# A hybrid decoder layer in one launch: half-block choice of experts, a second set of slots for the folds' weights, and a copy of turned probabilities moved to the vector engine

## What was changed

Three things. The folds' chunks go through six slots, three in `wbuf` and three in the space where the gathered rows go later. The choice of experts is done for four heads at a time: the first half's 64 indices, and its gates, are released before the second half's are worked out, with `LEAD` at 16 and the pieces of the second half at odd pairs 1 to 27 of their own block, those of a block's first half at even pairs 30 to 56 of the block before (in its last 16 pairs where the block begins a group). The copy of the second part of a head's turned probabilities (only there with more than four blocks of keys, that is in groups 2 and 3) goes from ScalarE, at the end of a step, to VectorE, at the head of the following step, before its row work. In `topk` every operation after the part shown has half the heads.

```diff
+HHALF = PHEADS // 2
+LEAD = 16
...
-LEAD = 24
...
+FRING = 6
+FOLD_RING = sum(n % FRING < WRING for n in range(FOLD_CHUNKS))
...
+        fbuf = at("fbuf", r0 + 40, [P, FRING - WRING, WCHUNK])
...
+        def fold_chunk(n):
+            return wbuf[:, n % FRING, :] if n % FRING < WRING else fbuf[:, n % FRING - WRING, :]
+
+        def fold_in(n):
+            return w_in[n % FRING] if n % FRING < WRING else f_in[n % FRING - WRING]
...
-                    load_chunk(2 * n + q, folds[kind][2 * part + q], WCHUNK)
+                    no = 2 * n + q
+                    if no >= FRING:
+                        sp.wait_ge(bank_set, FOLD_LAST[no - FRING] + 1)
+                    sp.dma_start(fold_chunk(no), folds[kind][2 * part + q]).then_inc(fold_in(no), 16)
...
-                if k == 0:
-                    pool.wait_ge(idx_set, b + 1)
+                if k % (EXPERTS // 2) == 0:
+                    pool.wait_ge(idx_set, n // (EXPERTS // 2) + 1)
...
-                    if p < PAIRS and at_pair == 0:
-                        act.wait_ge(gate_in, b + 1)
-                        act.activation(gate[:, b % 2, :], gate[:, b % 2, :], ACT.Exp).then_inc(gate_exp, 1)
...
-                def turned(i, part):
-                    n, first = key_blocks(g, i) * P, part * HALFC
-                    if first >= n:
-                        return
-                    j, m = g * HH + i, min(n - first, HALFC)
-                    act.wait_ge(turn_set, TURNS[j] + part + 1)
-                    if i >= 2 and part == 0:
+                def turned(i):
+                    j, m = g * HH + i, min(key_blocks(g, i) * P, HALFC)
+                    act.wait_ge(turn_set, TURNS[j] + 1)
+                    if i >= 2:
                         act.wait_ge(weigh_set, j - 1)
-                    act.copy(probT[:, i % 2, first:first + m], ps[:, 4, 0:m]).then_inc(pt_set, 1)
+                    act.copy(probT[:, i % 2, 0:m], ps[:, 4, 0:m]).then_inc(pt_set, 1)
...
-                        turned(i - 3, 0)
+                        turned(i - 3)
                     if 1 <= i < HH + 1:
                         exps(i - 1)
-                    if 3 <= i < HH + 3:
-                        turned(i - 3, 1)
...
-                        chunk_in(pe, 2 * n + q)
-                    chunks = [chunk(2 * n + q) for q in range(2)]
+                        pe.wait_ge(fold_in(2 * n + q), 16 * ((2 * n + q) // FRING + 1))
+                    chunks = [fold_chunk(2 * n + q) for q in range(2)]
...
-            def topk(b):
-
-                emptied(dve, b // HB, "ps", b % HB * 4 + 3)
-                psc, steps_t, picks_t = scores_s[:, b % HB], steps[b % HB], picks[b % HB]
-                for part in range(4):
-                    sets = range(4 * part, 4 * part + 4)
-                    for s in sets:
-                        dve.max(best_v[:, s, 0:8], psc[:, s, :])
+            def topk(b, half):
+
+                emptied(dve, b // HB, "ps", b % HB * 4 + 2 * half + 1)
+                psc, steps_t, picks_t = scores_s[:, b % HB], steps[b % HB][:, half], picks[b % HB][:, half]
+                sets = [(c, hd) for c in range(2) for hd in range(HHALF)]
+                for part in range(2):
+                    some = sets[4 * part:4 * part + 4]
+
+                    def scores(c, hd):
+                        return psc[:, c * PHEADS + half * HHALF + hd, :]
+
+                    for c, hd in some:
+                        dve.max(best_v[:, c * HHALF + hd, 0:8], scores(c, hd))
                     dve.drain()
                     yield
-                    for s in sets:
-                        dve.max_index(best_i[:, s, 0:8], best_v[:, s, 0:8], psc[:, s, :])
-                        dve.match_replace(rest[:, s % 8, :], best_v[:, s, 0:8], psc[:, s, :], LOWEST)
-                    dve.drain()
-                    for s in sets:
-                        dve.max(best_v[:, s, 8:16], rest[:, s % 8, :])
+                    for c, hd in some:
+                        n = c * HHALF + hd
+                        dve.max_index(best_i[:, n, 0:8], best_v[:, n, 0:8], scores(c, hd))
+                        dve.match_replace(rest[:, n, :], best_v[:, n, 0:8], scores(c, hd), LOWEST)
                     dve.drain()
                     yield
-                    for s in sets:
-                        dve.max_index(best_i[:, s, 8:16], best_v[:, s, 8:16], rest[:, s % 8, :])
+                    for c, hd in some:
+                        dve.max(best_v[:, c * HHALF + hd, 8:16], rest[:, c * HHALF + hd, :])
+                    dve.drain()
+                    for c, hd in some:
+                        n = c * HHALF + hd
+                        dve.max_index(best_i[:, n, 8:16], best_v[:, n, 8:16], rest[:, n, :])
+                    yield
...
-                dve.tensor_copy(idx[:, b % 2, :], sel_f[:, 0, :]).then_inc(idx_set, 1)
+                dve.tensor_copy(idx[:, b % 2, halves(half)], sel_f[:, 0, :]).then_inc(idx_set, 1)
...
-                    yield from topk(b)
-                    yield "block"
+                    for half in range(2):
+                        yield from topk(b, half)
+                        yield "half"
 
             def row_work():
 
                 chosen = choices()
                 done = [0]
 
-                def piece():
-                    if next(chosen, None) == "block":
+                def piece(upto):
+                    if done[0] < upto and next(chosen, None) == "half":
                         done[0] += 1
 
                 for p in range(-LEAD, PAIRS + 5):
                     b, at_pair = p // BLOCK_PAIRS, p % BLOCK_PAIRS
-                    if at_pair >= BLOCK_PAIRS - LEAD and (b + 1) % HB == 0 and b + 1 < BLOCKS and done[0] < b + 2:
-                        piece()
-                    if 2 <= at_pair < BLOCK_PAIRS - 6 and at_pair % 3 == 2 and p > 0 and (b + 1) % HB and done[0] < b + 2:
-                        piece()
-                    if p < PAIRS and at_pair == 0:
-                        assert p < 0 or done[0] >= b + 1
+                    if p >= 0 and at_pair < 28 and at_pair % 2:
+                        piece(2 * b + 2)
+                    if b + 1 < BLOCKS and (b + 1) % HB and 30 <= at_pair < 58 and at_pair % 2 == 0:
+                        piece(2 * b + 3)
+                    if b + 1 < BLOCKS and (b + 1) % HB == 0 and at_pair >= BLOCK_PAIRS - LEAD:
+                        piece(2 * b + 3)
+                    if 0 <= p < PAIRS and at_pair in (0, 30):
+                        assert done[0] >= 2 * b + 1 + at_pair // 30
...
+                def turned(i):
+                    j, n = g * HH + i, key_blocks(g, i) * P
+                    if n > HALFC:
+                        dve.wait_ge(turn_set, TURNS[j] + 2)
+                        dve.tensor_copy(probT[:, i % 2, HALFC:n], ps[:, 4, 0:n - HALFC]).then_inc(pt_set, 1)
+
                 for i in range(HH + 4):
+                    if i >= 4:
+                        turned(i - 4)
                     take(work, ROOM["head"])
```

More of the change, by code:

```diff
@@ L99 @@
 FOLD_CHUNKS = 2 * len(FOLDS)
+FRING = 6
+FOLD_RING = sum(n % FRING < WRING for n in range(FOLD_CHUNKS))
+assert FOLD_RING % WRING == 0
 def bank_jobs():
@@ L144, with fold_last_jobs @@
 COUNT = [EMPTIER[:n + 1].count(who) for n, who in enumerate(EMPTIER)]
-def chunk_last_jobs():
+def fold_last_jobs():
     last = []
@@ L152, in chunk_last_jobs @@
         last += [JOB["m", kind, (2 if kind == "kv" else 8) * (part + 1) - 1]] * 2
+    return last
+FOLD_LAST = fold_last_jobs()
+def chunk_last_jobs():
+    last = [job for n, job in enumerate(FOLD_LAST) if n % FRING < WRING]
     for g in range(NG):
@@ L171, in chunk_arrivals @@
     there, counts = [0] * WRING, []
-    for no in range(FOLD_CHUNKS + NG * CHUNKS):
-        c = (no - FOLD_CHUNKS) % CHUNKS
-        there[no % WRING] += 0 if no >= FOLD_CHUNKS and C_HEAD <= c < C_O else 16
+    for no in range(FOLD_RING + NG * CHUNKS):
+        c = (no - FOLD_RING) % CHUNKS
+        there[no % WRING] += 0 if no >= FOLD_RING and C_HEAD <= c < C_O else 16
         counts.append(there[no % WRING])
@@ L272, in layer_kernel @@
         hn = own("hn", [P, 3, D])
-        steps = [at(f"steps{s}", where[0] + 8 * s, [P, PHEADS, TOPK, TOPK], BF16) for s in range(HB)]
-        picks = [at(f"picks{s}", where[0] + 8 * s + 4, [P, PHEADS, TOPK, TOPK], BF16) for s in range(HB)]
+        steps = [at(f"steps{s}", where[0] + 8 * s, [P, 2, HHALF, TOPK, TOPK], BF16) for s in range(HB)]
+        picks = [at(f"picks{s}", where[0] + 8 * s + 4, [P, 2, HHALF, TOPK, TOPK], BF16) for s in range(HB)]
         scores_s = own("scores_s", [P, HB, 2 * PHEADS, PKEYS])
         rest = own("rest", [P, 8, PKEYS])
[L279 to L290, removed]
+        cand_v = at("cand_v", where[0] - 4, [P, HHALF, CAND])
+        cand_r = at("cand_r", where[0] - 2, [P, HHALF, CAND])
+        start_f = at("start_f", where[0] - 4, [P, HHALF, TOPK])
+        sel_f = at("sel_f", where[0] - 3, [P, 2, EXPERTS // 2])
```

(73 more changed lines are left out.)

## The program it belongs to

```python
h = h + mixer_block(rmsnorm(h, g_mix), ...)
h = h + memory_xattn(rmsnorm(h, g_x), rmsnorm(mem, g_mem), w_xq, w_xkv, w_xo)
# peer_ffn
s = einsum('thcd,hcnd->thcn', q, sub_keys)         # 2 x 128 scores for a head
s_top, i_top = top_k(s, 16)
cand_s = s_top[:, :, 0, :, None] + s_top[:, :, 1, None, :]
best_s, best_pos = top_k(cand_s, 16)
experts = take_along_axis(i0 * 128 + i1, best_pos); gates = softmax(best_s)
a = gelu(einsum('td,thkd->thk', xb, u_experts[experts])) * gates
h = h + einsum('thk,thkd->td', a, v_experts[experts])
out = rmsnorm(h, g_final)
```

## The kernel as it stood

| | |
|---|---|
| time, median of 3 | 3590.68 us |
| the profiled execution's own time | 3592.4 us |
| its span | 3590.6 us |
| PE / DVE / ACT / POOL busy | 2798.4 / 2195.6 / 921.5 / 1226.8 us |
| DMA over the span | 1247.25 MB, 347 GB/s, of it 1073.81 MB gathered rows |
| chain that ended last | PE 45%, DMA 29%, DVE 16%, issue 5% |
| one dot product of a row (DVE) | 1224 ns |
| one turned copy (ACT, 96 of them) | 473 ns |

### Profiler output for the unedited kernel

The page is one execution under the profiler, slowest core; times in us unless marked ns, Lnnn a source line. Parts: engine busy times, 40 slices in busy tenths (PEclk is TensorE's granted clock), DMA queues, the critical chain, the costliest instruction groups (busy, mean ns, idle before and its releaser), DMA issues.

```text
span 3590.6 us, 26559 instructions
## 1 busy us (share of the span) xinstructions
PE 2798.4 (78%) x8208; PEld 1499.9 (42%) x8208; DVE 2195.6 (61%) x4988; ACT 921.5 (26%) x2143; POOL 1226.8 (34%) x1051
## 2 busy tenths in 40 slices
PE   6788878788888688788988788788888566666666
PEld 5575366354335355453334354453335222222222
DVE  1012155876665867876665957775655967866665
ACT  1013111362321212462321122462421121112111
POOL 0000002434433334334443333333434444444553
PEclk9897988999999889999999899899999888888888
DMA  4332328999999989999999899889999999999998
GB/s 158 140 120 68 133 97 328 392 361 397 427 424 393 359 345 395 397 352 404 419 424 420 334 373 374 333 338 383 426 393 399 356 396 412 387 414 420 427 427 347
DMA packets 187437, 1247.25 MB, mean 347 GB/s; under 512 B 22048, under 2 KB 31264, under 8 KB 41376
## 3 DMA queue, kind: packets, MB, share of 16 engines
q0 software_dynamic: 147456, 1073.81, 73.7%
q1 hardware_dynamic: 36384, 154.98, 11.2%
q10 hardware_dynamic: 3456, 16.78, 1.1%
HBM read 1224.77 MB, written 20.71 MB: 347 GB/s over the span
## 4 chain that ended last, share of the span: by engine, by line
PE 45%; DMA 29%; DVE 16%; issue 5%; ACT 3%; DVEq 1%; POOL 1%; ACTq 0%; SPq 0%; POOLq 0%
DMA rows<-in_experts,idx 24%; PE ps L868 22%; PE ps L901 8%; PE ps L887 6%; DVE rows L1246 5%; DMA wbuf<-in_w_conv 2%; DVE acc_v L1257 2%; PE ps L919 2%; PE ps L1053 1%; POOL rows L580 1%; ACT diag L625 1%; DMA wbuf<-in_w_pq 1%; PE ps L932 1%; PE ps L937 1%; PE ps L852 1%
## 5 line engine op out<-in xcount | busy, mean ns | idle before, releaser
L868 PE MATMUL ps<-rows,diag 128*128 128x512 f32 x3072 | 1622.6, 673 | 547.4 <-ACT diag L625 546.9
L580 POOL DMA_INDIRECT rows<-in_experts,idx x1024 | 1223.0, 1194 | 2336.3 <-PE ps L868 1664.1
L1246 DVE CUSTOM_DVE_ANT_0 rows<-rows,hn 128x1024 f32<-128x1024 f32 x1024 | 1250.7, 1224 | 771.0 <-DMA rows<-in_experts,idx 759.0
L868 PEld LDWEIGHTS ps<-rows,diag 128*128 128x128 f32 x3072 | 635.1, 215 | 1393.0 <-ACT diag L625 709.3
L625 ACT ACTIVATE diag<-ident,weight 128x128 f32<-128x128 f32 x768 | 280.2, 396 | 1278.8 <-DVE weight L1295 1269.0
L901 PE MATMUL ps<-T,wbuf 128*128 128x256 f32 x1600 | 399.1, 403 | 85.7 <-DMA wbuf<-in_w_conv 42.0
L901 PEld LDWEIGHTS ps<-T,wbuf 128*128 128x128 f32 x1600 | 320.9, 203 | 185.9 <-DMA wbuf<-in_w_conv 48.4
L887 PE MATMUL ps<-wbuf,T 128*128 128x512 f32 x768 | 355.4, 600 | 17.9 <-DMA wbuf<-cross_b 5.0
L1257 DVE SCALAR_TENSOR_TENSOR acc_v<-rows,weight,acc_v 128x1024 f32<-128x1024 f32 x256 | 327.9, 1281 | 0.0
L629 ACT ACTIVATE gelu<-dots 128x2 f32<-128x2 f32 x512 | 104.0, 203 | 709.9 <-DVE dots L1246 709.0
L887 PEld LDWEIGHTS ps<-wbuf,T 128*128 128x128 f32 x768 | 145.3, 192 | 203.6 <-issue 176.9
(11 more groups left out here) (194 smaller groups left out, 1731.4 us busy)
## 6 DMA issues: line engine op xcount, KB each, us to landing
wbuf<-in_w_conv SPq DMA_DIRECT2D x24, 1024.0 KB, 9.3
wbuf<-in_w_o SPq DMA_DIRECT2D x16, 1024.0 KB, 9.3
wbuf<-cross_a SPq DMA_DIRECT2D x16, 1024.0 KB, 9.2
wbuf<-cross_b SPq DMA_DIRECT2D x16, 1024.0 KB, 9.6
wbuf<-in_w_pq SPq DMA_DIRECT2D x16, 1024.0 KB, 9.3
rows<-in_experts,idx POOLq DMA_INDIRECT x1024, 10.1
wbuf<-in_w_xkv SPq DMA_DIRECT2D x8, 1024.0 KB, 9.8
wbuf<-in_w_cq SPq DMA_DIRECT2D x8, 768.0 KB, 9.2
```

What stands on the lines that cost most here:

```text
L580: pool.indirect_dma_start(out=rows[n % RR][:], out_offset=None, in_=w["experts"][:, :], in_offset=bass.IndirectOffsetOnAxis(ap=idx[:, b % ...
L868: mm = pe.matmul(ps[:, 6 + half, :], diag[:, m % DIAGS, :], rows[n % RR][:, D + half * HALFC:D + (half + 1) * HALFC], start=(k == 0), stop ...
L1246: dve.tensor_tensor_reduce(out=rows[n % RR][:, 0:D], in0=rows[n % RR][:, 0:D], in1=hn[:, b % 3, :], scale=1.0, scalar=0.0, op0=ALU.mult, o ...
```

## Forecast, written ahead of the run

It took TensorE and the loads to bound the folds, the first indices the gather's start, then the DMA engines. 3590.7 - 36 - 30 - 10 + 16 = about 3531 us, range 3496 to 3566.

## Measured

The kernel now needs 1.4% less time.

The kernel after takes 3537.78 us (median of 4 runs, 3529.89 to 3538.76), against 3586.73 us of the kernel before on the same chip: a ratio of 0.986, 95% interval 0.9837 to 0.9884, or 49 us less. The profiled execution's own time, 3529.89 us, is the lowest of the four, and the one before (3592.4) lay above its median; the two traces therefore differ by 62.5 us in their spans, some 13 us more than the medians.

A forecast was written before the change was run, and what follows sets the result against it.

The forecast's parts named there:

- The folds: In the folds, nearly all of TensorE's seven waits of about 5.4 us for the next chunk go: -36 us.
- The start of the gather: At the gather's start, half a choice takes 26 us instead of 52, so rows start and end sooner: -30 us.
- a few us more: At TensorE's first row matmuls, the lead of 16 steps brings them to about 545 us, within the -30 us.
- Shorter pieces: At group boundaries, shorter pieces of the choice disturb the row pairs less: -10 us.
- The copy: In groups 2 and 3's attention, VectorE waits at step heads; some ten of 32 steps pay 2 us: +16 us.
- The way to the other side: Each of 32 locked steps costs some 4 us, 128 in all: about 3625 us; slower by over 0.3%: chance 0.04.

## Looking back

### Why the prediction was right in its time and wrong in its terms

The forecast was 3531 us, 60 less than before; measured were 3537.8, 49 less. That it came so near is luck: two large errors cancel. The main cause of the outcome is that two parts of the change win about 131 us, 90 by the choice in halves with its shorter lead and 41 by the six slots (each alone on the kernel before), and the moved copy gives 71 to 83 us of it back: with the copy alone put back on ScalarE, the kernel took 3462.6 us, 120 less than the kernel before of its series, where the whole change brings 49; moved alone, the copy made the kernel before 83 us slower. -41 - 90 + 83 = -48, so the parts add up within their intervals (28 to 48 us for the slots, 78 to 97 for the choice).

- **The folds: "seven such waits of about 5.4 us ... -36 us".** The waits were right (TensorE's idle time there fell from 38 to 1.4 us) and the step was short of a term: the clock. Before, behind each of the seven waits for a chunk a stretch at the lower level (1.2 GHz) began, and the granted clock was 0.90 over the folds; without the waits it was 1.00, at 2.4 GHz throughout, and the same matmuls took 110.6 instead of 125.7 us. The Trainium skill's page "TensorE: Matmul & The Clock Gate", in "Part 1: The HAM clock gate", says that the throttled state is the default and activity releases it; this trace agrees, as the clock fell behind each of the seven waits and rose again while TensorE worked. The folds ended 53 us sooner, and the slots alone gave 41 us (28 to 48) at the end.
- **The start of the gather: "rows that start 26 us sooner end sooner by about as much", -30 us.** The size was near, the reason for the most part wrong. The first indices set little of the start. The eight buffers fill, and the ninth row waits for TensorE's first row matmul, whose place in the front is set by the lead. Counted from the first group's scores, the indices came 21 us sooner with the choice in halves. With the old lead of 24 the ninth gather then came 9 us sooner than before and row 64 was done 8 us sooner; with the lead of 16 it was 28 and 26 us. The prediction had seen those buffers stand full and priced the lead at "a few us more"; it was some 18 of the 26 us. This is one trace of each, and the shorter lead with whole choices was not run; its indices, at 544 us, would come too late for row matmuls at 542.
- **Shorter pieces: "-10 us".** This is the term most undersized on the gaining side. With halves and the old lead row 64 was done 4 us sooner and row 1024 58 us sooner, so some 54 us came behind the start; with the lead of 16 it was 56 us. One stretch where a group begins went from 212 to 193 us for the same 64 rows: half of the next block's choice had left it, VectorE was busy 127 instead of 146 us, ScalarE waited 84.5 instead of 103.2 us for weights and TensorE 31.3 instead of 40.8 for diagonals. That accounts for 19 of the 56 us. Where the rest comes from, and whether finer pieces or the better spread do it, no run separates.
- **The copy: "some ten of 32 steps pay 2 us and the others a little: +16 us".** This step failed; it is +71 to +83 us. (Ten steps at 2 us are 20 us already, so the sum was short of its own terms as well.) The prediction set the copy, dot product, weight and diagonal (2.6 us) against TensorE's 2.4 us before its next row matmuls, and found them nearly even. It priced one path, and that path for ten steps. VectorE stood idle 105.6 us before the 32 copies, and the pieces of a choice, dot products and weights came only behind them: a wait at the head of a step holds all that stands behind it in the engine's queue. The Trainium skill's page "PSUM — Partial Sum Buffer", in "Engine vs sequencer instructions", states that VectorE's queue is strict FIFO; the trace agrees. With the copy on ScalarE VectorE waits for TensorE too, but in front of the scores' maxima, with the weights already given out (20.9 us in the last attention, against 53.0 in front of the copies). Held to the end of TensorE's step, it passes the delay to ScalarE, which waited 82.0 us for weights there instead of 16.0, and in one step went from a diagonal through gelu with its table, its own copy, and the exponentials with theirs, before TensorE could go on: that step took 9.1 us, where one of the same matmuls took 6.2 with the copy on ScalarE. And TensorE's idle time cost clock besides: 0.86 and 0.90 in the two attentions against 0.99 and 0.97, 35 us more for the same matmuls. The two attentions took 164 and 170 us; 119 and 134 with the copy back on ScalarE.
- **The way to the other side** named the held steps, a whole dot product, copy and piece in each of 32, and set them at 128 us. (With the gains of 76 us that sum gives 3643 us, not the 3625 that was written.) The mechanism is the one that acted, at some 60% of that size; it would have eaten up nearly the whole gain had the choice not brought more than twice what was forecast (90 us instead of 40).

The engine of the copy isn't what counts. Left on VectorE and put behind the row work of its step, it gave 3469.2 us, the same within the intervals as on ScalarE (ratios 0.968, 0.9658 to 0.9701, and 0.9656, 0.9637 to 0.9676, to the kernel before of their chip).

### What to carry to other kernels

Before putting a wait at the head of an engine's step, ask how far that engine runs ahead of the one it will wait for: that lead is what the wait destroys, and its price is the whole chain behind it, the other engines' work in the step and the clock too, not the one operation. Put such an operation behind the work that feeds others. Where a ring of buffers is fed ahead of its first consumer, look at the first transfer that must wait for a free buffer, since earlier inputs gain little if that one doesn't move.

### What the runs showed of the hardware that was not expected

TensorE's clock adds to the price of small waits. In the folds 37 us less of idle time brought 15 us more by clock (0.90 to 1.00), and in the two attentions 45 us of added idle time cost 35 us more (0.99 and 0.97 to 0.86 and 0.90): a removed or added wait counted for 1.4 and 1.8 times its length here.
